# A trailing fourth unit, one running sum of squares and a later job half at the stage heads of a two-layer diffusion step

## The edit

In each of the six stages only three units go along with the chunks; the fourth follows, with its step 0 behind step 3 of the others, its steps 1 and 2 behind step 5, and the rest behind step 7. VectorE keeps a running sum of the squares, so that one group of column sums (behind step 7) takes the place of four. The widening of the reciprocal root goes between steps 5 and 6 of the fourth unit. The second half of the stage's modulation job goes behind the sixth unit. VectorE's work of a chunk is put in another order, the weight remainder of the fifth unit of a feed-forward stage goes behind the scaling of the up half, the scaling of the projection's last tile goes ahead of a weight remainder, and the weights of the third unit of the output projection are prepared at that projection's start.

```diff
--- before.py
+++ after.py
@@ -331,7 +331,7 @@
         post_sd, post_inv, post_wide = S("post_sd", 3), S("post_inv", 3), S("post_wide", 3)
         x_new = S("x_new", 3 * NCH)
 
-        xsq_done, xsq_added, xsq_used = S("xsq_done", 12), S("xsq_added", 12), S("xsq_used", 12)
+        xsq_done, xsq_added, xsq_used = S("xsq_done", 12), S("xsq_added", 12), S("xsq_used", 3)
         pre_sd, pre_inv, pre_wide, rstd_ready = S("pre_sd", 3), S("pre_inv", 3), S("pre_wide", 3), S("rstd_ready", 3)
         nhi_done, nlo_done = S("nhi_done", 24), S("nlo_done", 24)
         in_scaled, in_copied = S("in_scaled", INT), S("in_copied", INT)
@@ -619,30 +619,33 @@
                            start=t == 0, stop=t == TT3 - 1)
                 return m
 
-            def pre_sum(layer, n, c):
-
-                pe.wait_ge(xsq_added.sem, xsq_added.at(layer, 4 * n + c + 1))
-                sums(S_ROW, sq[:, c % 2, :], c == 0, c == 3).then_inc(xsq_used.sem, 1)
-
             def first_units(layer, n, base, banks):
+
+                def one(u, k):
+                    last = three(bank[banks[u]][:, 0:TB], (base + u) % RAW, (base + u) % HIS, k, h_hi[:, k, :],
+                                 h_lo[:, k, :], k == 0, k == KT - 1)
+                    if k == KT - 1:
+                        last.then_inc(units_done.sem, 1)
 
                 norm_rows(layer, n, 0)
                 for k in range(KT):
                     pe.wait_ge(nlo_done.sem, nlo_done.at(layer, KT * n + k + 1))
-                    for u in range(4):
+                    for u in range(3):
                         if k == 0:
                             pe.wait_ge(unit_lo.sem, unit_lo.at(layer, base + u + 1))
-                        last = three(bank[banks[u]][:, 0:TB], (base + u) % RAW, (base + u) % HIS, k, h_hi[:, k, :],
-                                     h_lo[:, k, :], k == 0, k == KT - 1)
-                        if k == KT - 1:
-                            last.then_inc(units_done.sem, 1)
-                            if u == 1:
-                                pre_sum(layer, n, 3)
-                    if k % 2 and 3 <= k < KT - 1 or k == KT - 2:
-                        pre_sum(layer, n, (k - 3) // 2 if k % 2 else 2)
+                        one(u, k)
+                    if k == 3:
+                        pe.wait_ge(unit_lo.sem, unit_lo.at(layer, base + 4))
+                    for k3 in {3: (0,), 5: (1, 2)}.get(k, ()):
+                        one(3, k3)
+                pe.wait_ge(xsq_added.sem, xsq_added.at(layer, 4 * n + 4))
+                sums(S_ROW, sq[:, 0, :], True, True).then_inc(xsq_used.sem, 1)
+                for k3 in (3, 4, 5):
+                    one(3, k3)
                 pe.wait_ge(pre_inv.sem, pre_inv.at(layer, n + 1))
                 widen(PRE, 1).then_inc(pre_wide.sem, 1)
-                norm_rows(layer, n, 1)
+                for k3 in (6, 7):
+                    one(3, k3)
 
             def norm_job_turn(layer, n):
 
@@ -676,6 +679,8 @@
                             last = three(out, unit % RAW, unit % HIS, k, h_hi[:, k, :], h_lo[:, k, :], k == 0,
                                          k == KT - 1)
                         last.then_inc(units_done.sem, 1)
+                        if i == 1 and u == 1:
+                            norm_rows(layer, 2 * n, 1)
                         if job and u in (0, 2):
                             jn = i + (JOB_FFN[n] - first)
                             if u == 0:
@@ -723,6 +728,8 @@
                 first_units(layer, 1, B_IN, range(4))
                 for u in range(4, 12):
                     tile_of(B_IN + u, u, range(KT), True, True)
+                    if u == 5:
+                        norm_rows(layer, 1, 1)
                 norm_job_turn(layer, 1)
                 tile_of(B_IN + 12, 12, range(KT), True, True)
                 for j, (a, b) in enumerate(IN_PARTS):
@@ -928,12 +935,13 @@
                         last.then_inc(nhi_done.sem, 1)
                     if i:
                         c = i - 1
-                        if c >= 2:
-                            act.wait_ge(xsq_added.sem, xsq_added.at(layer, 4 * n + c - 1))
-                        A(xsq[:, c % 2, :, :], x[:, 2 * c:2 * c + 2, :], ACT.Square).then_inc(xsq_done.sem, 1)
+                        if c == 3:
+                            act.wait_ge(xsq_added.sem, xsq_added.at(layer, 4 * n + 1))
+                        to = xsq[:, (c - 1) % 2, :, :] if c else sq[:, :, :]
+                        A(to, x[:, 2 * c:2 * c + 2, :], ACT.Square).then_inc(xsq_done.sem, 1)
                     if i == 1:
                         hi_part(layer, base + 3)
-                act.wait_ge(xsq_used.sem, xsq_used.at(layer, 4 * n + 4))
+                act.wait_ge(xsq_used.sem, xsq_used.at(layer, n + 1))
                 A(sd[:, 1, 0:TT3], bank[STAT][:, S_ROW:S_ROW + TT3], ACT.Sqrt,
                   bias=epsc[:, :]).then_inc(pre_sd.sem, 1)
                 if n != 1:
@@ -1010,10 +1018,9 @@
                     copy(u)
                 hi_part(layer, B_IN + 16)
                 centre(5)
-                hi_part(layer, B_IN + 17)
                 hyena_tokens(layer)
                 copy(13)
-                hi_part(layer, B_IN + 18)
+                hi_part(layer, B_IN + 17)
 
             def mixers(layer):
                 def exponentials(g):
@@ -1063,6 +1070,7 @@
                 act.wait_ge(coef_ready.sem, coef_ready.at(layer, 3))
                 act.wait_ge(kv_stored.sem, kv_stored.at(layer, 16))
                 A(junk[:, 0:1], epsc[:, :], ACT.Sqrt)
+                hi_part(layer, B_OUT + 2)
                 for t in range(OUTT):
                     hi_part(layer, B_OUT + t + 3)
                     take_out(layer, B_OUT + t, KT + t, t)
@@ -1220,26 +1228,47 @@
                     dve.wait_ge(ss_clear.sem, ss_clear.at(layer, tile // KT + 1))
                 TT(ss[:, :], ss[:, :], sq[:, tile % 2, :], ALU.add).then_inc(ss_add.sem, 1)
 
-            def input_lo(layer, n, i, base):
-
-                if i == 0:
+            def input_lo(layer, n, k):
+
+                if k == 0:
                     dve.wait_ge(coef_ready.sem, coef_ready.at(layer, 2 * n))
-                for k in range(*CHUNKS[i]):
-                    dve.wait_ge(nhi_done.sem, nhi_done.at(layer, KT * n + k + 1))
-                    if k == 0:
-                        TT(h_lo[:, :, T:TB], coef_b[:, :, :], h_hi[:, :, T:TB], ALU.subtract)
-                    for s, cols in enumerate((CTX, LAT)):
-                        last = STT(out=h_lo[:, k, cols], in0=x[:, k, cols], scalar=coef_a[:, k, s:s + 1],
-                                   in1=h_hi[:, k, cols], op0=ALU.mult, op1=ALU.subtract)
-                    last.then_inc(nlo_done.sem, 1)
+                dve.wait_ge(nhi_done.sem, nhi_done.at(layer, KT * n + k + 1))
+                if k == 0:
+                    TT(h_lo[:, :, T:TB], coef_b[:, :, :], h_hi[:, :, T:TB], ALU.subtract)
+                for s, cols in enumerate((CTX, LAT)):
+                    last = STT(out=h_lo[:, k, cols], in0=x[:, k, cols], scalar=coef_a[:, k, s:s + 1],
+                               in1=h_hi[:, k, cols], op0=ALU.mult, op1=ALU.subtract)
+                last.then_inc(nlo_done.sem, 1)
+
+            def square_sum(layer, n, c):
+
+                if c < 4:
+                    dve.wait_ge(xsq_done.sem, xsq_done.at(layer, 4 * n + c + 1))
+                    if c > 1:
+                        dve.wait_ge(xsq_added.sem, xsq_added.at(layer, 4 * n + c - 1))
+                    TT(sq[:, :, :], sq[:, :, :], xsq[:, (c - 1) % 2, :, :], ALU.add).then_inc(xsq_added.sem, 1)
+                else:
+                    dve.wait_ge(xsq_added.sem, xsq_added.at(layer, 4 * n + 3))
+                    TT(sq[:, 0, :], sq[:, 0, :], sq[:, 1, :], ALU.add).then_inc(xsq_added.sem, 1)
+
+            def pre_chunk(layer, n, i, base):
+
                 if i == 1:
+                    input_lo(layer, n, 0)
+                elif i == 2:
+                    for k in (1, 2, 3):
+                        input_lo(layer, n, k)
+                elif i == 3:
                     lo_part(layer, base + 3)
-                if i:
-                    c = i - 1
-                    dve.wait_ge(xsq_done.sem, xsq_done.at(layer, 4 * n + c + 1))
-                    if c >= 2:
-                        dve.wait_ge(xsq_used.sem, xsq_used.at(layer, 4 * n + c - 1))
-                    TT(sq[:, c % 2, :], xsq[:, c % 2, 0, :], xsq[:, c % 2, 1, :], ALU.add).then_inc(xsq_added.sem, 1)
+                    for k in (4, 5):
+                        input_lo(layer, n, k)
+                elif i == 4:
+                    square_sum(layer, n, 1)
+                    square_sum(layer, n, 2)
+                    for k in (6, 7):
+                        input_lo(layer, n, k)
+                    square_sum(layer, n, 3)
+                    square_sum(layer, n, 4)
 
             def pre_rstd(layer, n):
 
@@ -1261,10 +1290,9 @@
```

(19 more changed lines are left out.)

## The computation

```python
# per layer; m = modulation from SiLU(c) through w_mod
h = rmsnorm(x, g[0]) * (1 + m[:, :, 0, 1]) + m[:, :, 0, 0]
x = x + 0.5 * m[:, :, 0, 2] * rmsnorm(swiglu(h, wg[0], wu[0], wd[0]), g[1])
h = rmsnorm(x, g[2]) * (1 + m[:, :, 1, 1]) + m[:, :, 1, 0]
p = h @ w_in
...
y = jnp.concatenate([y_f, y_h, y_a], axis=-1) @ w_out
x = x + m[:, :, 1, 2] * rmsnorm(y, g[3])
h = rmsnorm(x, g[4]) * (1 + m[:, :, 2, 1]) + m[:, :, 2, 0]
x = x + 0.5 * m[:, :, 2, 2] * rmsnorm(swiglu(h, wg[1], wu[1], wd[1]), g[5])

def rmsnorm(x, g):
    y = x * lax.rsqrt(jnp.mean(x * x, axis=-1, keepdims=True) + RMS_EPS)
    return y * g

def swiglu(h, wg, wu, wd):
    return (jax.nn.silu(h @ wg) * (h @ wu)) @ wd

def modulation(cvec, w, b):
    m = jax.nn.silu(cvec) @ w + b
```

## Where the time went without the edit

| what | value |
|---|---|
| median of 3 runs | 1686.12 us (1682.24 to 1686.85) |
| profiled execution | 1682.47 us, span 1680.7 us |
| TensorE matmul busy | 1594.9 us (95%) |
| VectorE busy | 877.8 us (52%) |
| ScalarE busy | 658.7 us (39%) |
| mean granted TensorE clock | 0.988 |
| TensorE in the chain that ended last | 87% |
| TensorE waits for w_lo | 15.1 us, 11 times, the longest 1.8 us |
| TensorE waits for h_lo | 3.7 us, 2 times, the longest 2.5 us |
| TensorE waits for the scaled projection (prj) | 8.1 us, 2 times, the longest 4.6 us |

### Profiler output for the unedited kernel

How to read it: one execution, slowest core, us unless ns; L and a number is a source line. 1 busy time by engine, 2 the same in 40 slices (tenths; PEclk the granted TensorE clock), 3 DMA queues, 4 the chain that set the end, 5 groups by cost and what they waited for, 6 DMA issues and landing times.

```text
span 1680.7 us, 23338 instructions
## 1 busy us (share of the span) xinstructions
PE 1594.9 (95%) x9502; PEld 1475.9 (88%) x9502; DVE 877.8 (52%) x1617; ACT 658.7 (39%) x1106; POOL 17.3 (1%) x38
## 2 busy tenths in 40 slices
PE   6799999999888999999999999999998899999997
PEld 2499989998865899999998998999896489999997
DVE  5655545325676555545336554533557656555433
ACT  2333334334525534434334433343353654444431
POOL 0000000000000000000000000000000000000000
PEclk9999999999999999999999999999999999999998
DMA  6833675345500533374353368634360053333432
GB/s 245 329 113 126 260 300 174 129 166 193 176 1 21 180 113 126 126 293 149 121 179 112 126 217 299 221 126 176 133 220 32 2 199 109 120 125 124 146 121 72
DMA packets 68006, 260.33 MB, mean 155 GB/s; under 512 B 8827, under 2 KB 9884, under 8 KB 67260
## 3 DMA queue, kind: packets, MB, share of 16 engines
q1 hardware_dynamic: 64572, 240.49, 40.8%
q0 software_dynamic: 3328, 18.35, 2.8%
HBM read 252.26 MB, written 6.55 MB: 154 GB/s over the span
## 4 chain that ended last, share of the span: by engine, by line
PE 87%; DVE 9%; DMA 2%; ACT 1%; issue 1%; SPq 0%; DVEq 0%; ACTq 0%
PE bank L524 26%; PE bank L526 25%; PE bank L525 25%; PE bank L533 2%; PE bank L855 1%; DMA w_raw<-w_gu 1%; PE bank L817 1%; PE bank L611 1%; DVE w_lo L1192 1%; PE bank L740 1%; DVE x L1263 1%; DVE y L1261 1%; DVE sb_s L1448 1%; PE bank L583 1%; ACT prob_t L1053 1%
## 5 line engine op out<-in xcount | busy, mean ns | idle before, releaser
L524 PE MATMUL bank<-h_hi,w_hi 128*128 128x386 f32 (+1 forms) x1760 | 606.6, 345 | 19.6 <-DVE w_lo L1192 15.1
L1192 DVE TENSOR_TENSOR w_lo<-w_raw,w_hi 128x1024 fp32r<-128x1024 f32 (+2 forms) x288 | 373.4, 1297 | 451.8 <-ACT w_hi L916 450.0
L526 PE MATMUL bank<-h_hi,w_lo 128*128 128x386 f32 (+1 forms) x1760 | 597.6, 340 | 0.0
L525 PE MATMUL bank<-h_lo,w_hi 128*128 128x386 f32 (+1 forms) x1760 | 597.1, 339 | 0.0
L916 ACT ACTIVATE w_hi<-w_raw 128x1024 fp32r<-128x1024 f32 (+2 forms) x288 | 321.4, 1116 | 441.5 <-DMA w_raw<-w_gu 196.2
L524 PEld LDWEIGHTS bank<-h_hi,w_hi 128*128 128x128 f32 x1760 | 333.4, 189 | 39.8 <-issue 20.4
L525 PEld LDWEIGHTS bank<-h_lo,w_hi 128*128 128x128 f32 x1760 | 334.1, 190 | 0.0
L526 PEld LDWEIGHTS bank<-h_hi,w_lo 128*128 128x128 f32 x1760 | 333.3, 189 | 0.0
L525 PE MATMUL bank<-hid_lo,w_hi 128*128 128x384 f32 x704 | 236.6, 336 | 0.0
L526 PE MATMUL bank<-hid_hi,w_lo 128*128 128x384 f32 x704 | 236.5, 336 | 0.0
L524 PE MATMUL bank<-hid_hi,w_hi 128*128 128x384 f32 x704 | 236.5, 336 | 0.0
(11 more groups left out here) (194 smaller groups left out, 1039.8 us busy)
## 6 DMA issues: line engine op xcount, KB each, us to landing
w_raw<-w_gu SPq DMA_DIRECT2D x176, 512.0 KB, 3.5
w_m<-w_mod SPq DMA_DIRECT2D x144, 512.0 KB, 6.3
w_raw<-w_dn SPq DMA_DIRECT2D x64, 704.0 KB, 4.0
w_raw<-w_in SPq DMA_DIRECT2D x26, 512.0 KB, 4.2
w_raw<-w_out SPq DMA_DIRECT2D x16, 512.0 KB, 3.6
cst<-consts POOLq DMA_DIRECT2D x8, 688.0 KB, 9.9
spec<-f_spec POOLq DMA_DIRECT2D x2, 2304.0 KB, 8.7
spc<-spec POOLq DMA_DIRECT2D x8, 576.0 KB, 5.5
```

Of the source, the lines that this page charges most:

```text
L524: mm(out, w_hi[:, wn, c], rhs_hi, start=first, stop=False)
L525: mm(out, w_hi[:, wn, c], rhs_lo, start=False, stop=False)
L526: return mm(out, w_lo[s][:, c], rhs_hi, start=False, stop=last)
L1192: TT(w_lo[unit % RAW][:, 0:n], w_raw[unit % RAW][:, 0:n], w_hi[:, unit % HIS, 0:n], ALU.subtract).then_inc(unit_lo.sem, 1)
```

## Expected

TensorE, nearly always fed around the stage heads at one matmul about every 0.18 us, was taken as the bound, stopping only for late weights or h_lo. Heads 11.5 us plus mixers 2 us gave 13.5 us, hence 1673 us, range 1667 to 1681.

## Measured

Run time went down by 1.0%.

The changed kernel takes 1666.78 us (median of 4, 1665.4 to 1667.65) against 1684.18 us (median of 4, 1681.69 to 1686.85) for the kernel before on the same chip: a ratio of 0.9896, 95% interval 0.9875 to 0.9916, some 17 us faster. The profiled spans are 1665.7 and 1680.7 us, 15.0 us apart; what follows accounts for these 15.0.

The account below looks back on a forecast made before the run.

Parts of the forecast that it names:

- Step 1: Six stage heads: the fifth unit starts about 4 us earlier, 3.5 us in a feed-forward stage.
- Step 2: Stage heads: the second half of the modulation job, 1.93 us, filled a gap before and becomes plain TensorE work.
- Step 3: Six stage heads: a net gain of about 1.9 us a stage, 11.5 us for six.
- Step 4: Mixers' start: with a w_lo of 1.22 us moved, the forward transform starts about 1.1 us earlier, twice: 2 us.
- Step 5: Stage heads, three units in step: new TensorE stops for h_lo of about 0.5 to 0.9 us, already counted.
- The way to the other side: Stage heads: VectorE's longer sums and h_lo pace hold three units, fifth starts no earlier, uncovered job halves cost: 1692 us; slower 0.04.

## Review

### Why the prediction was wrong: two terms mis-sized by the same thing

The forecast was 1673 us, 13 us faster, with a range down to 1667; the kernel took 1666.78 us, 17 us faster than the kernel before on the same chip. The direction was right. The time lies just below the range, and the parts of the sum were further off than the total. (Below, the stage read is the first input projection, and a low stretch is one of TensorE's work at the lower of its two clock levels, 1.2 GHz instead of 2.4.)

**The main cause of the gain.** Two things shorten TensorE's path. In the six stage heads the fifth unit starts 3.1 to 4.9 us earlier, since the first unit is finished earlier and with it the load into its slot; when the fourth unit was put back in step with the others, with its weight remainder, and nothing else, the kernel took 1691.0 us, 24 us more (27 by the ratios to the kernel before). Of the 23.1 us by which the six fifth units start earlier, about 10.7 belong to the trailing fourth unit, about 9.4 to the one group of column sums and VectorE's new order, which no run told apart, and 3.0 to two stretches at the lower clock that are gone (estimates from the starts in the three traces). And at the start of the mixers the forward transform waits less and then runs at the full clock; this order alone, in the kernel before, gave about 5 us (ratio 0.9970), and without it the changed kernel took 1673.97 us.

**Step 1, the fifth unit starts about 4 us earlier: right.** The starts of the fifth unit within their stages moved by 3.6, 4.1, 4.9, 3.3, 4.2 and 3.1 us. In the first and the third 1.5 us of it are a stretch at the lower clock that stood in the interleaved part before, behind waits of 2.5 and 1.8 us, and not after; without them it is 2.1 to 4.2 us. From the issue of its load to its first matmul the fifth unit took 6.6 us in the stage read, 5.9 us before, and the trailing unit's last steps cover most of that.

**Step 2, the moved half of the job is plain work of 1.93 us: right.** Where no low stretch stands in it, the time from the start of the fifth unit to the job's turn grew by 2.05 us. With the half put back ahead of the fifth unit, everything else as changed, the kernel took 1654.03 us, 10 to 13 us less. This part of the change costs time: TensorE stands idle for 1.6 to 2.9 us ahead of the fifth unit in each stage, just where the half had been.

**Step 3, the heads are worth 11.5 us: wrong, 6.2 us.** This is the step that failed first. Already its own terms did not give 11.5: two starts 4 us earlier and four 3.5 us earlier, less six halves of 1.93 us, are 10.4 us. In the trace the six earlier starts add up to 23.1 us, the six halves of the job take 12.3 back (2.05 each), and 10.8 are left, near what its terms give. The term that was put at nothing is the clock behind the pause. In three of the six stages the fifth unit ran in part at the lower clock (a mean of about 0.6 over windows of 3.5 and 4 us), its matmuls 0.32 us apart instead of 0.18, which takes 1.5 us each time, 4.6 in all, and leaves 6.2. (The heads had six low stretches before and seven after. Four of them, before and after, lay under the first half of the job, where they cost little: 0.3 us in the stage read. The other two before lay in the interleaved part of the first and the third stage, the other three after behind the pause.) The prediction counted idle time and treated what follows it as unchanged. In the last stage this, with the moved half, turned 3.1 us of earlier start into a loss of 0.4 us.

**Step 4, the mixers' start is worth 2 us: wrong, 7.9 us in the trace and about 5 us alone.** The wait itself shrank by 2.8 and 1.7 us, more than the 1.1 us of the one weight remainder: in layer 1 that remainder had itself waited 0.4 us for its weights, and in layer 0 a load had landed late. The rest of the miss is the clock again: the 16 matmuls of the transform took 5.2 us before and 3.5 us after, in both layers. The trace of the kernel before showed 5.38 us for them in layer 0, and a second transform of the same form took 3.72 us a few microseconds later; the difference was not asked about. That idle time was the reason is shown by filling the wait in the kernel before with 14 unused matmuls: the transform took 3.7 us in both layers and the kernel 1679.48 us, less by a ratio of 0.9982.

**Step 5, new stops of TensorE for h_lo of 0.5 to 0.9 us: near.** There are two in five of the six stages, 0.3 to 0.7 us each and 0.9 to 1.3 us together. A small cost was missed: the last unit of the output projection waits some 0.8 us for an eviction in each layer, 1.2 us more in both together than before. It does not come from preparing the weights of the third unit at that projection's start: with the order around the end of the input projection put back, and this with it, the changed kernel had 2.1 us of such waits, and the kernel before with that order alone had none. Its cause stays open.

**The way to the other side did not come about.** The prediction named one way to a slower kernel, 1692 us: that VectorE's longer sums hold up the first three units so far that the fifth starts no earlier. VectorE had the last running sum ready before TensorE asked for it in the stage read (its pass ended at 400.3 us, the column sums began at 401.5).

So two misses partly cancelled: the heads gave 5.3 us less than forecast and the mixers' start 5.9 us more. That the total came so near is luck. Both misses come in large part from the same effect: 4.6 us lost behind the pauses in the heads, 3.0 us won elsewhere in them, 3.4 us won in the transforms and 1.6 us in one attention. Taken out of the 15.0 us of the traces, this leaves about 11.6 us for the order of the work itself (an estimate from these rows). The Trainium skill, in "TensorE: Matmul & The Clock Gate", section "HAM oscillation — how this bites in real kernels", describes a kernel in which TensorE waits for a transfer between groups of matmuls and every following group starts at the lower clock. The traces here agree in part: the mean granted clock was 0.62 behind a wait of 4.59 us and 0.63 behind one of 2.00 us, but it stayed at 1.00 behind waits of 2.46 and 3.34 us.

**What stays open.** Whether the clock falls behind a given wait is not settled. In the changed kernel with the old order around the end of the input projection, it fell behind a wait of 3.33 us in layer 0 and not behind one of 3.34 us in layer 1; in the changed kernel itself it fell behind waits of 2.00 us and not behind one of 2.46 us. Filling the pauses ahead of the fifth unit with unused work cleared them of low stretches (the heads became 4.0 us shorter), but two came back in the attentions, and the kernel took 1665.8 us, the same as without the filling. Some 3 us of any such comparison can therefore be the placing of these stretches and not the change.

### What to carry to other kernels

Price a pause of TensorE of about 2 us or more as the pause and the slow stretch that may follow it (here 1.5 to 1.7 us), and look in the rows before for groups of one form that take longer in one place than in another. Letting one of several interleaved units trail, so that the first is finished early and its slot can be loaded again while work is left, brought the fifth units forward by about 1.8 us a stage here, and the saved sums with the new order of VectorE's work by about 1.6. And work that fills a pause ahead of a late operand is free where it stands; moving it behind that operand makes it cost its full time.

### What the runs showed of the hardware that was not expected

- In the kernel before, the granted clock of TensorE was 1.00 during the wait ahead of the transform in layer 0 and low in the work behind it (a mean of 0.62 over 461.0 to 465.5 us).
- A low stretch in the units, the transforms or the attention cost 1.5 to 1.7 us, and each kernel had from 5 to 12 of them. Under the first half of the job, with TensorE to wait for h_lo behind it anyway, one cost 0.3 us. Added work of 3.3 us inside the wait ahead of the transform removed the stretch behind it in both layers, and the kernel was 3 us faster.
- Low stretches moved: changes elsewhere in the kernel made them come and go in the attention, whose own longest waits (2.1 us and 1.7 us) were the same in the kernel before and the changed one.
